# Second runs of an expert placed behind its first, with down weights requested by ScalarE

## The chip, the cores and the metric

The kernel runs on one core of a Trainium2 chip. The metric is the device time of one execution in microseconds (us). Four compute engines work from their own instruction streams: TensorE (PE: matmuls, PEld: its weight loads), VectorE (DVE), ScalarE (ACT) and GpSimd (POOL). SyncE (SP) only requests transfers here. Transfers that SP requests go through DMA queue q1, those that ACT requests through q10, and both are served by the same 16 DMA engines.

## The reference, cut to what matters

One layer of a decoder trunk: input projection, attention over a prompt and over a paged cache, a convolution branch, then a mixture of experts over 264 tokens (256 of the prompt, 8 samples). Only the last part is touched.

```
logits = x @ w_router + b_router                      # 264 x 32
top_logits, top_idx = top_k(logits, 4); top_w = softmax(top_logits)
for e in range(32):
    gu = x @ w_gate_up[e] + b_gate_up[e]              # 1024 -> 2048
    gate = minimum(gu[:, :1024], 7); up = clip(gu[:, 1024:], -7, 7)
    act = (up + 1) * gate * sigmoid(1.702 * gate)
    out = out + combine[:, e] * (act @ w_down[e] + b_down[e])   # 1024 -> 1024
```

An expert works only on the tokens that chose it, in runs of at most 64 (`CAP`). With the reference's inputs, experts 15 and 30 have 83 and 85 tokens and need a second run; the other thirty have 7 to 58 and need one.

## The kernel before

**Items and steps.** A run of one expert is an item. The 32 first runs are items 0 to 31, the second runs follow as items 32 and 33. PE works in steps: step i does the gate and up products of item i (`gate_up`, L863, eight pieces c = 0 to 7) and, in its second half, the down products of item i-1 (`down`, L881, four pieces k = 0 to 3). Between the pieces PE turns and scatters the results of item i-2 and gathers the tokens of item i+1 (`step`, L911). Steps 2 to 32 are a loop (L1007), step 33 stands behind it, and a tail does the last item's down products.

**Weights.** All expert weights come through `ring`, 12 places of 1 MB: places 0 to 7 hold the eight gate-up pieces of an item, places 8 to 11 its four down pieces. A gate-up piece is moved in rows of 8 KB, a down piece in rows of 4 KB. PE waits for a place with `full[place]` and counts each piece that it has used in `weights_used`, 12 a step.

**The order of the loads.** SP requests every piece through one queue (`load_chunk`, L344). Its loop (L394) asks for gate-up piece c of the next item when PE has used piece c of this one, and for down piece k when PE has used down piece k of the item before: the pieces stand in the queue in the order in which PE uses them, each requested 12 pieces ahead. Second runs load their expert's gate, up and down weights again (L407); the last item's down pieces go to places 0 to 3, requested as these come free (L410).

**ScalarE in a step.** ACT copies columns and rows, half of the gate-up sums, scales the gathered tokens, applies the sigmoid, and at the step's end copies the down sums out of PSUM (`copy_out`, L1206), which waits for the step's last down piece. It requests no weights.

**The list of items.** DVE counts the tokens of each expert and works out which experts need more runs (L1683 to L1705); ACT sends that through DRAM into `items` (L1229 to L1236). DVE reads an item's expert and chunk by a register load in each step (`item`, L1611).

Of the kernel before, what the change touches and what calls it, by code (L numbers as in the profile page):

```python
# [5 lines left out]
F32 = mybir.dt.float32  # L6
# [17 lines left out]
extras_loaded extras_stored pool_consts x_turned x_copied params_turned params_copied smp_products  # L24
# [8 lines left out]
acc_init extras_made items_ready b_turned b_copied pad_zeroed sel_ready selw_ready  # L33
# [6 lines left out]
def trunk_step(nc, x_prompt, x_sample, cache_k, cache_v, cache_logf, state_conv, page_table,  # L40
# [26 lines left out]
    extras_scratch = nc.dram_tensor("extras_scratch", [N_EXTRA + 2, 2], I32, kind="Internal").ap()  # L67
# [19 lines left out]
    with ExitStack() as ctx:  # L87
# [33 lines left out]
        items = sb("items", [1, LIST, 2], I32)  # L121
        extra_items = sb("extra_items", [P, 2], I32)
        n_extra_i = sb("n_extra_i", [1, 2], I32)
# [62 lines left out]
        flags, prefix = rt[:, 641:769], rt[:, 769:897]  # L186
        eidx = rt[:, 897:903]
# [8 lines left out]
        weight_sum, shift_1 = v_cols[:, 1216:1248], v_cols[:, 1248:1280]  # L196
        y_rows_1 = [h_nat[:, 0, :], proj[:, 5 * CH:5 * CH + D], h_nat[:, 2, :]]
# [43 lines left out]
        def loaded(place, i):  # L241

            before = 16 * (SEC + 3) if place < 4 else 32 * (K_USES + V_USES) if place < 8 else 32 * V_USES
            return i * 16 + (before if place < 4 else before + 16)

        @block.sync
        def _(sp):
# [107 lines left out]
            def load_down(e, place, i):  # L355
                for k in range(4):
                    sp.wait_ge(sem["weights_used"], (i - 1) * PLACES + (place + k + 1))
                    load_chunk(dn_v[bass.ds(e, 1), k, :, :, :].rearrange("o p t n -> (o p) t n"), place + k)

# [42 lines left out]
            def expert_of(i):  # L402
                return sp.value_load(items[0:1, bass.ds(i, 1), 0:1].rearrange("o a b -> o (a b)"),
                                     min_val=0, max_val=E - 1)
# [16 lines left out]
        def _(pool):  # L421
# [31 lines left out]
            nc.gpsimd.iota(items[:, :, :], pattern=[[1, LIST], [0, 2]], base=0, channel_multiplier=0)  # L453
# [6 lines left out]
            nc.gpsimd.memset(items[:, :, 1:2].bitcast(F32), 0.0)  # L460
# [47 lines left out]
        def _(pe):  # L508
# [354 lines left out]
            def gate_up(i, c, place):  # L863

                pe.wait_ge(full[place], loaded(place, i))
# [15 lines left out]
            def down(i, place, chunks, b=2):  # L881

                pe.wait_ge(sem["act_ready"], i)
                for k in chunks:
                    pe.wait_ge(full[place + k], loaded(place + k, i))
# [24 lines left out]

            def step(i, first=False, last=False):  # L911

                pe.wait_ge(sem["xg_ready"], i * KT + (1 if first else KT))
                pe.wait_ge(sem["gu_copied"], i * 2)
                gate_up(i, 0, 0)
# [3 lines left out]
                gate_up(i, 1, 1)  # L919
                if first:  # L920
                    pe.wait_ge(sem["wT_copied"], 1)
                    turn_last_tile()
                    gate_up(i, 2, 2)
                    pe.wait_ge(sem["yT_copied"], 8)
                    bias_down(range(0, 2))
                    gate_up(i, 3, 3)
                    bias_down(range(2, 4))
                    gate_up(i, 4, 4)
                    pe.wait_ge(sem["acc_init"], KT)
                else:  # L930
                    turn_columns(i - 2)
                    gate_up(i, 2, 2)
# [3 lines left out]
                    gate_up(i, 3, 3)  # L936
                    scatter(i - 2, range(2, 4))
                    gate_up(i, 4, 4)
# [5 lines left out]
                gate_up(i, 5, 5)  # L944
                gate_up(i, 6, 6)
                if not last:
                    turn_tokens(i + 1)
                gate_up(i, 7, 7)
                down(i, KT, range(0, 1))
                turn_gate_up(i + 1)  # L950
                down(i, KT, range(1, 4))
# [27 lines left out]
            pe.wait_ge(sem["items_ready"], 1)  # L979
            n_items = pe.value_load(items[0:1, LIST - 1, 0:1], min_val=0, max_val=N_EXTRA) + E  # L980
# [30 lines left out]
            down(n_items, 0, range(0, 1), 1)  # L1011
            turn_sums(1)
            turn_columns(n_items - 2)
            down(n_items, 0, range(1, 2), 1)
            scatter_rows(n_items - 2, False)
            turn_columns(n_items - 1)
            down(n_items, 0, range(2, 4), 1)
# [12 lines left out]
        def _(act):  # L1030
# [189 lines left out]
            def copy_columns(n):  # L1220
# [3 lines left out]

            copy_rows(0)
# [3 lines left out]
            act.wait_ge(sem["extras_made"], 1)  # L1229
            act.dma_start(extras_scratch, extra_items[0:N_EXTRA + 2, :]).then_inc(sem["extras_stored"], 16)  # L1230
            act.dma_start(items[0:1, LIST - 1, :], n_extra_i[:, :]).then_inc(sem["extras_loaded"], 16)
            act.wait_ge(sem["extras_stored"], 16)
            act.dma_start(items[0:1, E:E + N_EXTRA + 2, :], extras_scratch.unsqueeze(0))\
                .then_inc(sem["extras_loaded"], 16)
            act.wait_ge(sem["extras_loaded"], 32)
            act.sem_inc(sem["items_ready"], 1)  # L1236
# [3 lines left out]
            n_items = act.value_load(items[0:1, LIST - 1, 0:1], min_val=0, max_val=N_EXTRA) + E  # L1240
# [11 lines left out]
            copy_out(1, PLACES - 1)  # L1252
            with act.Fori(2, n_items - 1) as i:
# [5 lines left out]
                copy_out(i, PLACES - 1)  # L1259
            i = n_items - 1  # L1260
# [3 lines left out]
            copy_out(i, PLACES - 1)  # L1264
            copy_columns(n_items - 2)
# [17 lines left out]
        def _(dve):  # L1283
# [327 lines left out]
            def item(n):  # L1611
                e = dve.value_load(items[0:1, bass.ds(n, 1), 0:1].rearrange("o a b -> o (a b)"),
                                   min_val=0, max_val=E - 1)
                c = dve.value_load(items[0:1, bass.ds(n, 1), 1:2].rearrange("o a b -> o (a b)"),
                                   min_val=0, max_val=5)
                return e, c
# [65 lines left out]
            for c in range(4):  # L1682
                ts(flags[:, c * E:(c + 1) * E], counts, float(CAP * (c + 1)), None, ALU.is_gt)  # L1683
            fence()
            v.tensor_tensor_scan(prefix, flags, flags, 0.0, ALU.add, ALU.bypass)
            fence()
            dve.wait_ge(sem["gather_mm"], 1)
            one_hot(sel, 1, 0, False).then_inc(sem["sel_ready"], 1)

            ts(flags, prefix, kidx, None, ALU.is_le)  # L1690
            fence()
            v.tensor_reduce(eidx[:, 0:1], flags, X, ALU.add)
            fence()
            ts(eidx[:, 1:2], eidx[:, 0:1], float(E), None, ALU.is_ge)
            for c in range(2, 5):
                fence()
                stt(eidx[:, 1:2], eidx[:, 0:1], float(E * c), eidx[:, 1:2], ALU.is_ge, ALU.add)
            fence()
            stt(eidx[:, 2:3], eidx[:, 1:2], -float(E), eidx[:, 0:1], ALU.mult, ALU.add)
            fence()  # L1700
            v.tensor_copy(extra_items[:, 0:1], eidx[:, 2:3])
            ts(extra_items[:, 1:2], eidx[:, 1:2], 1.0, None, ALU.add)
            v.tensor_copy(n_extra_i[:, 0:1], prefix[0:1, 127:128])
            v.memset(n_extra_i[:, 1:2].bitcast(F32), 0.0)
            dve.drain().then_inc(sem["extras_made"], 1)  # L1705
# [12 lines left out]
            n_items = dve.value_load(items[0:1, LIST - 1, 0:1], min_val=0, max_val=N_EXTRA) + E  # L1718
# [121 lines left out]
```

## Time and profile before

| | us |
|---|---|
| median of 3 runs (1522.13 to 1525.75) | 1525.04 |
| the profiled execution | 1525.17 |
| its span, first to last instruction | 1523.4 |
| PE busy | 1437.7 (94%) |
| matmuls with gate-up weights (L870) | 516.4 |
| matmuls with down weights (L889) | 252.3 |

The experts' steps fill the last two thirds of the span: step 2 begins near 547 us and step 33 ends near 1493 us. The page's row on the DMA engines shows them busy at 0.9 or more in nearly every slice of that stretch, at 416 to 419 GB/s. A line of the chain of waits that names SPq L344 is SP standing in the request of a piece.

### The profile page before, as it was taken

To read this page: it belongs to the slowest core of one execution; us is meant where nothing else is said; L and a number is where in the kernel's file an instruction comes from. 1 tells how busy PE (TensorE), PEld (TensorE's weight loads), DVE (VectorE), ACT (ScalarE), POOL (GpSimd) and SP (SyncE) were. 2 spreads that over 40 slices of the span, in tenths; PEclk is the share of its full clock that TensorE was granted. 3 is DMA by queue.
4 is the path that set the end of the run, shared out by engine and by line. 5 is a ranking of instruction groups with operands and counts; after the bars stand their busy time and mean duration, and the time that the engine had idled before them with its cause. 6 is when DMAs were issued, how large, how long until landed. Compare 5 with 4: busy or idle time off the path is not lost.

```text
span 1523.4 us, 21891 instructions
## 1 busy us (share of the span) xinstructions
PE 1437.7 (94%) x6949; PEld 669.3 (44%) x6949; DVE 630.0 (41%) x1384; ACT 298.0 (20%) x746; POOL 93.1 (6%) x78
## 2 busy tenths in 40 slices
PE   8988899999999999999999999999999999999996
PEld 6766686445764333333333333333333333333332
DVE  0597979998234323332232323222322223232323
ACT  1202012445201121121121112112111211121111
POOL 2345520000000000000000000000000000000000
PEclk9999998899998999999999999999999999999998
DMA  9799995893932999999999999999999999999994
GB/s 286 233 355 379 369 302 233 335 383 110 353 111 111 342 387 417 417 418 418 417 418 418 418 416 418 419 418 416 419 418 417 416 419 419 416 417 419 418 415 183
DMA packets 152660, 551.97 MB, mean 362 GB/s; under 512 B 21734, under 2 KB 63263, under 8 KB 117788
## 3 DMA queue, kind: packets, MB, share of 16 engines
q1 hardware_dynamic: 151598, 549.09, 91.6%
q10 hardware_dynamic: 1022, 2.40, 0.4%
q8 instruction: 19, 0.31, 0.1%
q14 instruction: 21, 0.17, 0.0%
HBM read 548.00 MB, written 4.40 MB: 363 GB/s over the span
## 4 chain that ended last, share of the span: by engine, by line
PE 53%; DMA 18%; SPq 15%; DVE 6%; DVEq 4%; issue 2%; ACT 1%; POOL 1%; POOLq 0%; ACTq 0%
PE pb L870 19%; DMA ring<-in_w_gate_up 14%; SPq L344 14%; PE pb L533 9%; PE pb L889 7%; PE pb L819 4%; PE pb L853 3%; DVEq L1323 3%; DMA ring<-in_w_down 2%; PE pb L878 1%; PE pb L626 1%; DVE proj L1380 1%; DVEq L1289 1%; PE pb L725 1%; PE pb L843 1%
## 5 line engine op out<-in xcount | busy, mean ns | idle before, releaser
L870 PE MATMUL pb<-ring,v_nat 128*64 128x512 f32 x2176 | 516.4, 602 | 28.2 <-DMA ring<-in_w_gate_up 24.7
L870 PEld LDWEIGHTS pb<-ring,v_nat 128*64 128x64 f32 x2176 | 140.6, 137 | 308.2 <-issue 235.1
L889 PE MATMUL pb<-ring,proj 128*64 128x512 f32 x1088 | 252.3, 598 | 2.9 <-DMA ring<-in_w_down 1.5
L533 PE MATMUL pb<-xT,ring 128*128 128x264 f32 x1024 | 239.2, 396 | 15.5 <-DMA ring<-in_w_in 15.2
L533 PEld LDWEIGHTS pb<-xT,ring 128*128 128x128 f32 x1024 | 198.9, 195 | 54.3 <-issue 14.5
L1033 ACT COPY v_nat<-pb 128x512 f32<-128x512 f32 (+1 forms) x108 | 63.0, 586 | 624.3 <-PE pb L819 340.3
L889 PEld LDWEIGHTS pb<-ring,proj 128*64 128x64 f32 x1088 | 72.7, 136 | 151.8 <-issue 119.5
L1677 DVE TENSOR_TENSOR xT<-xT,pb 128x264 f32<-128x264 f32 x256 | 92.6, 424 | 95.1 <-PE pb L853 95.1
L1634 DVE COPY v_nat<-pb 128x512 f32<-128x512 f32 x34 | 23.5, 692 | 184.5 <-PE pb L870 184.5
L819 PE MATMUL pb<-proj,v_nat 128*64 128x512 f32 x408 | 94.7, 597 | 0.7 <-DVE v_nat L1570 0.7
L1625 DVE TENSOR_SCALAR lf<-asc 128x128 f32 (+1 forms) x102 | 28.8, 339 | 151.9 <-PE pb L860 151.9
L471 POOL TENSOR_TENSOR ring<-ring 128x1024 f32<-128x1024 f32 x32 | 82.0, 2566 | 93.0 <-DMA ring<-in_cache_k 36.6
L1183 ACT ACTIVATE v_nat<-pb,cpar 128x64 f32<-128x64 f32 x272 | 84.5, 425 | 1.2 <-PE pb L843 1.2
L1644 DVE TENSOR_TENSOR proj<-pb,asc 128x256 f32<-128x256 f32 x136 | 48.2, 417 | 76.0 <-PE pb L878 76.0
L853 PE MATMUL pb<-lf,v_nat 64*128 64x264 f32 x512 | 74.3, 409 | 0.0
L853 PEld LDWEIGHTS pb<-lf,v_nat 64*128 64x128 f32 x512 | 44.1, 186 | 55.6 <-DVE xT L1677 26.0
L1629 DVE TENSOR_SCALAR v_nat<-asc 128x64 f32 (+3 forms) x102 | 19.3, 246 | 118.7 <-PE pb L819 117.8
L1033 ACT COPY proj<-pb 128x264 f32 (+4 forms) x58 | 22.8, 400 | 191.4 <-PE pb L533 168.2
L1317 DVE TENSOR_REDUCE S_smp<-ring 128x1024 f32 x48 | 58.2, 1212 | 3.2 <-issue 3.2
L1380 DVE SCALAR_TENSOR_TENSOR proj<-proj,cw 128x255 f32<-128x255 f32 (+14 forms) x120 | 56.1, 471 | 2.1
L1657 DVE TENSOR_TENSOR proj<-proj 128x512 f32<-128x512 f32 x34 | 23.5, 692 | 77.6 <-PE pb L889 77.5
L819 PEld LDWEIGHTS pb<-proj,v_nat 128*64 128x64 f32 x408 | 29.1, 138 | 58.3 <-issue 56.7
(294 smaller groups left out, 969.7 us busy)
## 6 DMA issues: line engine op xcount, KB each, us to landing
ring<-in_w_gate_up SPq DMA_DIRECT2D x272, 1024.0 KB, 20.1
ring<-in_w_down SPq DMA_DIRECT2D x136, 1024.0 KB, 23.9
ring<-in_cache_k SPq DMA_DIRECT2D x64, 512.0 KB, 6.1
ring<-in_cache_v SPq DMA_DIRECT2D x64, 512.0 KB, 7.0
ring<-in_w_in SPq DMA_DIRECT2D x28, 1024.0 KB, 8.6
ring<-q_scratch SPq DMA_DIRECT2D x8, 512.0 KB, 8.2
ring<-in_w_attn_proj SPq DMA_DIRECT2D x4, 1024.0 KB, 10.6
ring<-in_w_out SPq DMA_DIRECT2D x4, 1024.0 KB, 12.4
```

The lines of the kernel that those rows point to most:

```text
L344: sp.dma_start(ring[:, place, :].rearrange("p (t n) -> p t n", t=2), src).then_inc(full[place], 16)
L471: nc.gpsimd.tensor_tensor(prodP[j % 2], ring[:, 4 + g // 2, (g % 2) * D:(g % 2 + 1) * D], qb[par], ALU.mult).then_inc(sem["prodP_full"], 1)
L533: last = mm(pb[m % 2][:, 0:TOK], w[:, k, (m % 2) * P:(m % 2 + 1) * P], src[:, k, :], start=(k == 0), stop=(k == KT - 1))
L819: last = mm(pb[3][half * CAP:(half + 1) * CAP, :], sel[:, t, :], y_rows_1[t][:, half * 512:(half + 1) * 512], start=t == 2, stop=t == 1)
L853: last = mm(pb[b][:, 0:TOK], out_sb[r, q * P:(q + 1) * P], selT[r, :], start=True, stop=True)
L870: last = mm(pb[b][half * CAP:(half + 1) * CAP, :], lhs, ring[:, place, c0:c0 + 512], start=c == 0, stop=c == KT - 1)
L889: last = mm(pb[b][half * CAP:(half + 1) * CAP, :], act_buf[:, 2 * k + t, :], ring[:, place + k, c0:c0 + 512], start=k == 0 and t == 0, sto ...
L1033: return nc.scalar.copy(out, in_)
L1183: last = nc.scalar.activation(xg[:, j, half * CAP:(half + 1) * CAP], bank(4, 4)[:, j, half * CAP:(half + 1) * CAP], ACT.Identity, bias=b_c ...
L1317: return v.tensor_reduce(S_smp[:, g, bass.ds(s * H, H)], prod.rearrange("p (h d) -> p h d", h=H), X, ALU.add)
L1380: stt(acc, proj[:, bass.ds(u0, SEQ - d)], w_d, acc, ALU.mult, ALU.add)
L1677: tt(accT[:, k, :], accT[:, k, :], pb[b][:, 0:TOK], ALU.add)\
```

## The change

Items are reordered: an expert's second run comes directly behind its first. The gate-up places are not loaded again for it; SP loads the gate-up weights of the next expert only when the second run uses the pieces (`first_item` gives the item number of an expert's first run). Every run still loads its down weights, but ACT asks for them now, all four pieces one behind the other after `copy_out`, also for the last item. The list of items is worked out on DVE, turned into a row by three small matmuls on PE behind the third gate-up piece of item 0, and copied into `items` by DVE; the way through DRAM is gone. PE reads the number of the expert (its visit) by a register load at the head of each step. The core of the diff:

```
@@ SP
+            sp.wait_ge(sem["items_ready"], 1)
             with sp.Fori(2, E) as e:
-                load_gate_up(e, e)
-                load_down(e - 1, KT, e)
-            sp.wait_ge(sem["items_ready"], 1)
-            n_extra = sp.value_load(items[0:1, LIST - 1, 0:1], min_val=0, max_val=N_EXTRA)
-            n_items = n_extra + E
...
-            with sp.If(n_extra):
-                with sp.Fori(E, n_items) as i:
-                    load_gate_up(expert_of(i), i)
-                    load_down(expert_of(i - 1), KT, i)
-            load_down(expert_of(n_items - 1), 0, n_items)
+                load_gate_up(e, first_item(sp, e))
@@ PE
+            def visit_of(i):
+                return pe.value_load(items[0:1, 2, bass.ds(i, 1)], min_val=0, max_val=E)
             def step(i, first=False, last=False):
+                now = 1 if first else visit_of(i)
...
-                gate_up(i, 0, 0)
+                gate_up(now, 0, 0)
...
                 gate_up(0, c, (8 + c) % 12)
+                if c == 2:
+                    pe.wait_ge(sem["list_made"], 1)
+                    pe.wait_ge(sem["yT_copied"], 6)
+                    for r in range(3):
+                        last = mm(pb[7][0:1, r * LIST:(r + 1) * LIST], list_cols[0:LIST, r:r + 1],
+                                  ident[0:LIST, 0:LIST], start=True, stop=True)
+                    last.then_inc(sem["list_mm"], 1)
@@ ACT
+            def load_down(i):
+                e = act.value_load(items[0:1, 0, bass.ds(i, 1)], min_val=0, max_val=E - 1)
+                for k in range(4):
+                    act.dma_start(ring[:, KT + k, :].rearrange("p (t n) -> p t n", t=2),
+                                  dn_v[bass.ds(e, 1), k, :, :, :].rearrange("o p t n -> (o p) t n"))\
+                        .then_inc(full[KT + k], 16)
...
-            act.wait_ge(sem["extras_made"], 1)
-            act.dma_start(extras_scratch, extra_items[0:N_EXTRA + 2, :]).then_inc(sem["extras_stored"], 16)
...
                 sigmoid(i + 1)
                 copy_out(i, PLACES - 1)
+                load_down(i)
```

On SP, the end of the loop over the experts. Before, the last gate-up piece of an item is followed by the four down pieces of the item before, each behind a wait of its own:

```order
L352 REGISTER_ALU
L344 ISA [waits weights_used]
L344 DMA ring<-in_w_gate_up 128x2048
L357 REGISTER_ALU
L344 ISA [waits weights_used]
L344 DMA ring<-in_w_down 128x2x1024
```

In the changed kernel the loop opens with a register load of the item number and closes behind the gate-up pieces:

```order
L246 TENSOR_LOAD proj
L246 ISA x2
L357 ISA
L349 ISA [waits weights_used]
L349 DMA ring<-in_w_gate_up 128x2048
```

The down pieces have left this queue, and with them its order by use. On ACT, the end of a step in the loop. Before, the copy of the down sums is the step's last work, and the next step's copy of columns (into `lf`) follows the branch:

```order
L1218 ACTIVATE proj<-proj 128x512 [waits gate_ready]
L1208 REGISTER_ALU
L1033 COPY v_nat<-pb 128x512 [waits weights_used]
L1253 ISA
L1253 COMPARE_AND_BRANCH
```

In the changed kernel a register load and the requests of the four down pieces (here the first two; the other two read alike) stand between the copy and the branch:

```order
L1219 ACTIVATE proj<-proj 128x512 [waits gate_ready]
L1209 REGISTER_ALU
L1034 COPY v_nat<-pb 128x512 [waits weights_used]
L1228 ISA
L1228 TENSOR_LOAD proj
L1228 ISA x2
L1230 ISA
L1230 DMA ring<-in_w_down 128x2x1024
```

All four requests now stand behind the one wait of the copy in front of them, which is for the step's last down piece.

## Rows read from the trace of the kernel before

**Rows 1.** Page, DMA issues: tensors, engine, operation, count, size, us to landing

```profile
ring<-in_w_gate_up SPq DMA_DIRECT2D x272, 1024.0 KB, 20.1
ring<-in_w_down SPq DMA_DIRECT2D x136, 1024.0 KB, 23.9
```

**Rows 2.** Chain of waits, early steps: start us, us, what

```profile
598.05 5.30 PE pb L889 x24
...
626.30 5.30 PE pb L889 x24
```

**Rows 3.** Chain of waits, later steps

```profile
1026.59 18.02 DMA ring<-in_w_gate_up
...
1068.23 4.95 SPq L344
...
1086.84 17.99 DMA ring<-in_w_gate_up
```

**Rows 4.** Stretches: span, busy of PE, PEld, DVE, ACT, POOL; clock, DMA, GB/s

```profile
517.00:785.00 268.00, 268.00 (x1319) 99.30 (x1320) 87.02 (x234) 47.93 (x120) 0.00 (x0) 1.00 1.01 410
...
1025.00:1265.00 240.00, 230.88 (x1110) 79.94 (x1108) 68.52 (x184) 41.20 (x104) 0.00 (x0) 1.00 1.02 418
```

**Rows 5.** PE in order of time, around one early step: start us, us, what

```profile
654.48 5.37 PE L889 MATMUL pb<-ring,proj 128*64 128x512 f32 x24
...
659.68 3.60 PE L870 MATMUL pb<-ring,v_nat 128*64 128x512 f32 x16
...
679.89 1.89 PE L889 MATMUL pb<-ring,proj 128*64 128x512 f32 x8
...
682.74 5.37 PE L889 MATMUL pb<-ring,proj 128*64 128x512 f32 x24
687.94 3.60 PE L870 MATMUL pb<-ring,v_nat 128*64 128x512 f32 x16
```

**Rows 6.** ACT in order of time, same step: [idle before <-releaser]

```profile
659.90 0.59 ACT L1033 COPY v_nat<-pb 128x512 f32<-128x512 f32 x1 [2.58 <-PE pb L889]
663.85 0.38 ACT L1033 COPY lf<-pb 128x264 f32<-128x264 f32 x1 [3.36 <-PE pb L860]
```

**Rows 7.** Line L344: ns min/median/max, first and last start us

```profile
L344 SPq DMA_DIRECT2D ring<-in_w_down x136: 368/3714/4962, 496.5 to 1483.5; - x136
...
DMA to landing us min/median/max: 4.7/20.7/26.7
```

**Rows 8.** Tile `items`: a register load on ACT, ns min/median/max

```profile
L1240 ACTq TENSOR_LOAD <-items x1: 494/494/494, 508.2 to 508.2; - x1
```

**Rows 9.** DMA queues from 124.5 to 126.0 us: packets, MB, share of 16 engines

```profile
q10 hardware_dynamic: 133, 0.48, 78.9%
q1 hardware_dynamic: 152, 0.14, 26.3%
```

**Rows 10.** DMA from 1085.3 to 1115.4 us, one later step

```profile
DMA packets 2240, 12.58 MB, mean 418 GB/s; under 512 B 192, under 2 KB 192, under 8 KB 1216
...
q1 hardware_dynamic: 2240, 12.58, 101.9%
```

**Rows 11.** All engines in order of time near 120 us

```profile
119.88 6.09 SPq L272 DMA_DIRECT2D ring<-q_scratch  x1
119.93 0.35 ACTq L1091 DMA_DIRECT2D out<-v_nat  x1
```

**Rows 12.** Stretches around an idle PE, columns as in rows 4

```profile
93.60:96.80 3.20, 0.00 (x0) 0.00 (x0) 2.25 (x2) 0.38 (x1) 2.37 (x2) 1.00 1.06 375
97.10:100.40 3.30, 3.30 (x8) 2.50 (x8) 3.13 (x4) 0.00 (x0) 0.00 (x0) 0.50 1.04 396
```

**Rows 13.** PE in order of time, end of step 33 and the tail

```profile
1491.50 1.94 PE L889 MATMUL pb<-ring,proj 128*64 128x512 f32 x8 [0.62 <-DMA ring<-in_w_down]
...
1502.67 3.65 PE L889 MATMUL pb<-ring,proj 128*64 128x512 f32 x16
```

**Rows 14.** PE in order of time, three small matmuls during item 0

```profile
507.63 0.50 PE L898 MATMUL pb<-ident,asc 128*32 128x128 f32 x3
```

More of the change, by code:

```diff
@@ L185, in trunk_step @@
         counts = rt[:, 609:641]
-        flags, prefix = rt[:, 641:769], rt[:, 769:897]
-        eidx = rt[:, 897:903]
+        flags = rt[:, 641:769].rearrange("p (c e) -> p c e", e=E)
+        more, ends, begun = rt[:, 769:802], rt[:, 802:835], rt[:, 835:868]
+        visit, expert, first, again, chunk = (rt[:, 868 + i:869 + i] for i in range(5))
+        list_cols = rt[:, 880:883]
         iota_f = asc[:, 904:1288]
@@ L244, in loaded, with first_item, last_item @@
             return i * 16 + (before if place < 4 else before + 16)
+        def first_item(engine, visit_no):
+            return engine.value_load(items[0:1, 3, bass.ds(visit_no, 1)], min_val=0, max_val=E + N_EXTRA) + 1
+        def last_item(engine):
+            return engine.value_load(items[0:1, 3, LIST - 2:LIST - 1], min_val=0, max_val=N_EXTRA) + E
         @block.sync
@@ L861, in turn_columns, with gate_up @@
                 last.then_inc(sem["selw_turned"], 1)
-            def gate_up(i, c, place):
-                pe.wait_ge(full[place], loaded(place, i))
+            def gate_up(visit_no, c, place):
+                pe.wait_ge(full[place], loaded(place, visit_no))
                 lhs = xg[:, c % 4, c // 4 * CAP:(c // 4 + 1) * CAP]
@@ L879, in turn_gate_up, with down @@
                 last.then_inc(sem["gu_turned"], 1)
-            def down(i, place, chunks, b=2):
+            def down(i, loads, chunks, b=2):
+                place = KT
                 pe.wait_ge(sem["act_ready"], i)
                 for k in chunks:
-                    pe.wait_ge(full[place + k], loaded(place + k, i))
+                    pe.wait_ge(full[place + k], loaded(place + k, loads))
                     for t in range(2):
@@ L918, in step @@
                     pe.wait_ge(sem["xg_ready"], i * KT + KT)
-                gate_up(i, 1, 1)
+                gate_up(now, 1, 1)
                 if first:
@@ L931, in step @@
                     turn_columns(i - 2)
-                    gate_up(i, 2, 2)
+                    gate_up(now, 2, 2)
                     pe.wait_ge(sem["selT_copied"], i - 1)
@@ L943, in step @@
                     gather(i + 1)
-                gate_up(i, 5, 5)
-                gate_up(i, 6, 6)
+                gate_up(now, 5, 5)
+                gate_up(now, 6, 6)
                 if not last:
                     turn_tokens(i + 1)
-                gate_up(i, 7, 7)
-                down(i, KT, range(0, 1))
+                gate_up(now, 7, 7)
+                down(i, i, range(0, 1))
                 turn_gate_up(i + 1)
-                down(i, KT, range(1, 4))
+                down(i, i, range(1, 4))
             def turn_last_tile():
@@ L979, in _ @@
             pe.wait_ge(sem["items_ready"], 1)
-            n_items = pe.value_load(items[0:1, LIST - 1, 0:1], min_val=0, max_val=N_EXTRA) + E
+            n_items = last_item(pe)
             step(1, True)
@@ L1009, in _ @@
             step(n_items - 1, last=True)
-            down(n_items, 0, range(0, 1), 1)
+            loads = n_items
+            down(n_items, loads, range(0, 1), 1)
             turn_sums(1)
             turn_columns(n_items - 2)
-            down(n_items, 0, range(1, 2), 1)
+            down(n_items, loads, range(1, 2), 1)
             scatter_rows(n_items - 2, False)
             turn_columns(n_items - 1)
-            down(n_items, 0, range(2, 4), 1)
+            down(n_items, loads, range(2, 4), 1)
             scatter_rows(n_items - 1, True)
@@ new lines, in _ @@
+            v.memset(more[:, 0:1], 0.0)
+            fence()
+            v.tensor_tensor_scan(ends, more, more, 0.0, ALU.add, ALU.bypass)
+            fence()
+            stt(ends, ends, float(1 - SLOT0), iota_f[:, 0:E + 1], ALU.add, ALU.add)
+            fence()
+            ts(begun, ends, kidx, None, ALU.is_le)
+            fence()
+            v.tensor_reduce(visit, begun, X, ALU.add)
+            tt(begun, begun, ends, ALU.mult)
+            fence()
+            v.tensor_reduce(first, begun, X, ALU.max)
@@ L1687, in _ @@
+            ts(again, visit, float(E), None, ALU.is_ge)
+            fence()
+            stt(list_cols[:, 0:1], again, -float(E), visit, ALU.mult, ALU.add)
+            stt(list_cols[:, 1:2], again, kidx, first, ALU.add, ALU.subtract)
+            v.tensor_copy(list_cols[:, 2:3], visit)
+            dve.drain().then_inc(sem["list_made"], 1)
             dve.wait_ge(sem["gather_mm"], 1)
             one_hot(sel, 1, 0, False).then_inc(sem["sel_ready"], 1)
-            ts(flags, prefix, kidx, None, ALU.is_le)
@@ L1691, in _ @@
[L1691 to L1705, printed above, removed]
+            ts(items[0:1, 3, 1:E + 2], ends[0:1, :], -1.0, None, ALU.add)
+            ts(items[0:1, 3, LIST - 2:LIST - 1], ends[0:1, E:E + 1], -float(E), None, ALU.add)
+            ts(items[0:1, 3, LIST - 1:LIST], more[0:1, E:E + 1], 1.0, None, ALU.add)
@@ L1707, in _ @@
+            dve.wait_ge(sem["list_mm"], 1)
+            v.tensor_copy(items[0:1, 0:3, :].rearrange("o a n -> o (a n)"), pb[7][0:1, 0:3 * LIST])
+            dve.drain().then_inc(sem["items_ready"], 1)
             dve.wait_ge(sem["exps_r"], 1)
```

57 lines of the change are left out of this document (23 added, 34 removed).

## The prediction

> **What bounds the kernel now.** I read the page's DMA issues first, then the chain of waits in order of time, then the stretches, then PE and ACT within one step, and last the DMA queues in short windows. The issues give the amount of work: 272 gate-up pieces and 136 down pieces, that is 34 items of 8 and 4 pieces, so both second runs reload everything [rows 1]. The chain has two regimes. Early it runs through PE alone and the same place of a step comes back after 626.30 - 598.05 = 28.25 us [rows 2]: the step is as long as its matmuls. Later it runs through gate-up transfers and through SP standing in requests, and returns after 1086.84 - 1026.59 = 60.25 us for two steps, 30.12 each [rows 3]. That is the rate of the transfers: one step moves 12.58 MB at 418 GB/s, 30.1 us, on DMA engines that are never free [rows 10], and PE has 9 us of gaps in 240 [rows 4]. The loads thus need 1.87 us a step more than PE. The first steps are paid out of the lead with which the ring starts, PE without a gap to 785 us [rows 4]; the others wait for DMA. Step 6 starts at 659.68 [rows 5], so step 2 four steps earlier, at 546.7; step 33 ends at 1491.50 + 1.94 = 1493.4 [rows 13]. These 947 us are nine steps of 28.25 and 23 of 30.12.
>
> Within a step PE reaches the first down piece 679.89 - 659.68 = 20.2 us after the start and the fourth, two pieces of 1.75 behind the second, at 682.74 + 3.5 - 659.68 = 26.5 us [rows 5]. These two numbers decide what follows.
>
> **The change part by part.**
>
> *Gate-up loads saved.* 16 pieces of 1.05 MB are not moved: 16.8 MB at 418 GB/s, 40 us of DMA time. The most that the path could gain from it is the whole of DMA's excess, 23 x 1.87 = 43 us, if later steps came back to 28.25.
>
> *Reordering.* The second runs become items 16 and 32 and the step count stays 34. In steps 15 and 31, the first runs, no gate-up place comes free, so only down pieces move (10 us of transfers in 28): DMA idles there, and the saved time is partly lost.
>
> *Down weights on ACT.* Before, a down piece is requested 12 pieces ahead and stands in the one queue in the order of use. After, all four are requested when the step has ended, and the fourth must be there 26.5 us later. ACT's copy starts 0.05 us after the last matmul (654.48 + 5.37 = 659.85 to 659.90 [rows 5, 6]). The register load takes 0.49 us [rows 8] and a few register operations, together some 0.7, beside the copy. A piece needs at least 4.7 us from request to landing [rows 7], 2.5 of them its own transfer, so 2.2 fixed. The four pieces alone would land at 0.05 + 0.7 + 2.2 + 10 = 13 us, well in time. But they are not alone: from the step's first pieces on, SP asks for the next item's eight gate-up pieces, and these are on the other queue. How do the DMA engines divide themselves between q1 and q10? The trace of before has one stretch with both queues full. From 124.5 to 126 us SP's queue carried the input projection in rows of 1 KB, ACT's queue the stored keys and values in rows of 4 KB: 152 packets against 133, 0.14 MB against 0.48, 26% of engine time against 79 [rows 9]. So rows alternate about one for one, whatever their size. Gate-up rows are of 8 KB and down rows of 4, so ACT would get 4 of every 12 KB, a third, and SP two thirds. The work stands in the same proportion, 8 pieces to 4. Both queues then finish together, after all 12.58 MB have moved: 30.1 us, and the fourth down piece lands at 0.05 + 0.7 + 2.2 + 30.1 = 33 us, 6.5 us after PE wants it. Its eight matmuls (1.75) end the step at 34.8, and only then are the next four requested. The lead of the ring can't help, since the request itself waits for the step's end. It is a closed loop of request, shared transfer and last matmuls.
>
> *The clock.* PE would stand still for some 6.5 us a step. Where it stood still from 93.6 to 96.8 us, the granted clock behind that was 0.50, the lower of its two levels (1.2 instead of 2.4 GHz), for 3.3 us [rows 12]. The eight matmuls behind the wait would take up to 1.75 us more; I take 1.2. The slow matmuls at the step's start lie in the slack. Step: 36.0 us.
>
> *Which steps.* Steps 2 to 33 are 32. Steps 15, 31 and 33 have no gate-up loads beside them and stay at 28.25; 29 are stretched. 29 x 36.0 + 3 x 28.25 = 1129 us against 947: +182.
>
> *The tail.* Before, the last item's matmuls on pieces 3 and 4 begin 1502.67 - 1493.4 = 9.3 us after step 33 ends and take 3.65 [rows 13]: done at 12.9. After, the last piece lands at 13 us, alone on the engines, and its matmuls end at 14.8: +2.
>
> *ACT.* Value load and four requests (0.38 each when the queue has room [rows 7]) fill about 2.8 us of the 3.36 that ACT waits for the next copy of columns [rows 6]: free as long as a request does not stand still. Of ACT's work behind, that copy is the first, PE's scatter waits for it, and each late us beyond the cover costs one.
>
> *The rest.* The three small matmuls cost about what three such cost elsewhere, 0.5 us [rows 14]. Their wait for DVE's list can cost nothing (DVE has some 3 us before PE gets there) or 1 us. PE's register load per step, 0.5 to 0.7 us, is run by a sequencer that works ahead of the matmuls and costs nothing; without that cover it would be at most 0.7 x 32 = 22, within the slack of a stretched step. SP's register load stands ahead of a wait. POOL loses two writes of `items` in its start.
>
> Sum, against the profiled execution (1525.17, within 0.2 us of the median): 1525.2 + 182 + 2 + 0.5 = 1710.
>
> **The rivals.**
>
> 1. *The same loop with a larger share for ACT.* With a share f the fourth piece lands at 3 + 10/f. At 0.40 that is 28 us, and with 1.75 for the matmuls the loop is no longer than the transfers' 30.1. At 0.36 the step is 32.5: 29 x 32.5 + 85 - 947 = +80, 1608 with the tail. For it: in [rows 9] q1 also carried small rows, so that the alternation is not clean. Between: 1550 to 1675.
>
> 2. *Even shares in bytes (f of 0.40 or more), a result on the other side.* Down pieces land in time, the loop does not bind, DMA's total does. Five steps (15, 16, 31 to 33) take 28.25. If the lead carries none of the other 27: 27 x 30.12 + 5 x 28.25 = 955, +8, 1535 with the tail. If it carries ten before step 15 and all behind 16 but four: 25 x 28.25 + 7 x 30.12 = 917, -30, 1498. Early requests of four pieces push gate-up pieces back, so a lead of four or five steps in each stretch is nearest: 14 x 28.25 + 18 x 30.12 = 938, -9, 1519. It decides from f = 0.40 on. The Trainium skill (DMA: Bandwidth & Descriptors, Queues, rings and completion order) says that a DMA engine takes turns between its queue rows by packets, typically of about 9 to 17 descriptors. If a packet is a whole piece's share of one engine, turns are even in bytes and this rival holds. By that rule the projection's shares, larger than the stores', would have had most of the engine time near 125 us; the trace shows them with the smaller part [rows 9].
>
> 3. *ACT stands in its requests.* SP's requests of down pieces took 3.7 us in the median because its queue was full [rows 7]. At that price ACT is held 15 us, the copy of columns is 11 us late, of which 6.5 lie in slack: another 4.5 x 29 = 130, some 1840. Against it: while SP stood 6.09 us, ACT issued in 0.35 [rows 11], so room is counted by queue, and ACT's four pieces are half of what SP had outstanding (a landing of 20 to 24 us is eight pieces or more [rows 1]).
>
> 4. *The second runs do not keep their weights* (the visit number stalls, or loads come again). That would give two more stretched steps, +16, 1726, inside the forecast's range.
>
> **How the numbers follow.** Forecast 0.72, own range 1675 (no loss of clock, 29 x 1.2 less) to 1755 (the full 1.75 and q1 favoured, about 1.5 more a step); rival 1: 0.12; rival 2: 0.13; rival 3: 0.03; rival 4 is counted with the forecast. The range 1550 to 1755 holds the forecast and rival 1, 0.84 less the edges: about 0.8. A measurement of this kernel tells 0.3% (4.6 us) from no change. Of rival 2, 0.08 fall under 1520.5, 0.03 within 4.6 us, 0.02 above. Faster 0.08, same 0.03, slower 0.89.
>
> **What would show it.** Right: in a step between 2 and 14 PE waits about 6 us for the fourth down piece and a little for the third, none for gate-up pieces; the step is 35 to 37 us, and 28 in steps 15 and 31; DMA is idle for the last 4 or 5 us of a step; in a window 5 to 25 us into a step q1 moves twice the bytes of q10; the granted clock drops once a step. Wrong: equal bytes on both queues and steps of 28 to 31 us (rival 2); requests on ACT of over 1 us (rival 3); waits for `items` at a step's head; waits for gate-up pieces.

## The result, and the profile after

| | before | after |
|---|---|---|
| median (us) | 1525.22 | 1579.77 (1570.89 to 1581.47, 4 runs) |
| ratio, 95% interval | | 1.0350 (1.0309 to 1.0392) |
| profiled execution, its span | 1525.17, 1523.4 | 1578.63, 1576.9 |

Slower, as forecast, but by 55 us and not by 185, and faster than the forecast's own range (1675 to 1755). The page of the changed kernel, matmul groups, queues and issues (they answer to [rows 1, 10]; the group's columns are line, engine, operation, tiles, count, busy us, mean ns, and behind the second bar the idle time before it and what ended it):

```profile
L858 PE MATMUL pb<-ring,v_nat 128*64 128x512 f32 x2176 | 518.9, 609 | 1.3 <-ACT v_nat L1184 1.3
L878 PE MATMUL pb<-ring,proj 128*64 128x512 f32 x1088 | 271.5, 637 | 63.9 <-DMA ring<-in_w_down 63.9
...
q1 hardware_dynamic: 113390, 393.89, 64.0%
q10 hardware_dynamic: 36893, 140.82, 22.8%
...
ring<-in_w_gate_up SPq DMA_DIRECT2D x256, 1024.0 KB, 12.3
ring<-in_w_down ACTq DMA_DIRECT2D x132, 1024.0 KB, 14.6
```

PE no longer waits for gate-up pieces at all. It waits 63.9 us for down pieces, and the down matmuls, the same 1088, are busy for 271.5 us instead of 252.3: some run at the lower clock. 16 gate-up pieces have gone from the issues.

The chain of waits in order of time (start us, us, what), two neighbouring passages, which answer to [rows 2, 3]:

```profile
709.75 27.33 DMA ring<-in_w_down
737.12 2.79 PE pb L878 x8
739.91 4.28 PE pb L858 x16
...
763.70 5.32 PE pb L878 x24
771.48 27.47 DMA ring<-in_w_down
798.99 3.21 PE pb L878 x8
```

The chain goes from ACT's last request through the fourth down piece to its eight matmuls, but not once a step: it comes back after 771.48 - 709.75 = 61.7 us, which is two steps. PE in order of time shows them (it answers to [rows 5]; in brackets the idle time):

```profile
737.12 2.79 PE L878 MATMUL pb<-ring,proj 128*64 128x512 f32 x8 [3.30 <-DMA ring<-in_w_down]
739.70 4.49 PE L858 MATMUL pb<-ring,v_nat 128*64 128x512 f32 x16
...
763.63 5.37 PE L878 MATMUL pb<-ring,proj 128*64 128x512 f32 x24
768.83 3.60 PE L858 MATMUL pb<-ring,v_nat 128*64 128x512 f32 x16
...
798.99 1.51 PE L878 MATMUL pb<-ring,proj 128*64 128x512 f32 x4 [3.47 <-DMA ring<-in_w_down]
```

The step that begins at 739.70 has no wait; the steps before and behind it wait over 3 us for the fourth piece. Read so from step 1 to step 33, 13 of the 32 distances between the first down products of neighbouring steps are 33 to 36 us (34.8 in the mean), and the rest 28 to 30, but for the last (26.5, as step 33 gathers no tokens).

**Where the 53.5 us of span went.** Step 2 starts at 548.64 (546.7 before). Step 33 ends at 1534.33 + 5.37 = 1539.7 (1493.4 before). So the 32 steps take 991.1 us instead of 947: +44. The start gives +2, within what the kernels below show for the same start (537 to 544 us for the first down product). What is left is the tail, 37.2 us instead of 30.0, +7:

```profile
1534.33 5.37 PE L878 MATMUL pb<-ring,proj 128*64 128x512 f32 x24
1545.74 3.68 PE L878 MATMUL pb<-ring,proj 128*64 128x512 f32 x8 [6.05 <-DMA ring<-in_w_down]
...
1556.36 3.65 PE L878 MATMUL pb<-ring,proj 128*64 128x512 f32 x16
```

PE stands 6.05 us for the first piece of the last item, and its eight matmuls then take 3.68 instead of the usual 1.94.

**Why every second step.** Stretches of the DMA queues (packets, MB, share of 16 engines): a stretched step from ACT's last request to its end, 709.8 to 740; then the first part of a short step, 742.6 to 746.4; then its middle, 747 to 763:

```profile
q1 hardware_dynamic: 1156, 8.42, 67.0%
q10 hardware_dynamic: 1088, 4.19, 34.7%
...
q10 hardware_dynamic: 391, 1.54, 100.4%
q1 hardware_dynamic: 2, 0.02, 1.0%
...
q1 hardware_dynamic: 599, 4.38, 65.5%
q10 hardware_dynamic: 601, 2.33, 36.2%
```

With both queues full, rows alternate one for one and ACT gets the forecast third, now seen in this kernel and not only in [rows 9]. But the short step starts with q10 alone, for some 4 us, in which one and a half pieces move. SP in order of time says why:

```profile
742.66 4.43 SPq L349 DMA_DIRECT2D ring<-in_w_gate_up  x3
```

SP asks for its first piece 3 us into the step, when PE has used one, and its rows begin to move only near 746.4. Its queue was empty until then, because the stretched step before had lasted long enough to move everything. In the short step it is the other way round: 28 us at 418 GB/s carry 11.8 MB, less than the 12.58 that the two queues hold, so that SP's last pieces are still moving when the next step starts, and ACT has company from its first row. The queues behind that start (768.83), from 768.9 to 773 us:

```profile
q1 hardware_dynamic: 211, 1.47, 86.2%
q10 hardware_dynamic: 55, 0.23, 13.4%
```

ACT's requests are cheap, as the forecast took them (ns min/median/max of line L1230):

```profile
L1230 ACTq DMA_DIRECT2D ring<-in_w_down x132: 379/385/887, 549.6 to 1542.4; - x132
```

### The profile page after: what moved, and what is told of

Read it like the earlier page. It is cut to its first block, busy times and chain, and to the rows that moved or that the text cites. A ratio compares the mean times of both kernels' runs of the same rounds, so it can differ in the third digit from the quotient of the medians.

```text
span 1576.9 us, 22129 instructions
## 1 busy us (share of the span) xinstructions
PE 1454.4 (92%) x6955; PEld 679.3 (43%) x6956; DVE 632.5 (40%) x1389; ACT 298.0 (19%) x747; POOL 91.2 (6%) x76
## 4 chain that ended last, share of the span: by engine, by line
PE 50%; DMA 32%; DVE 6%; DVEq 4%; ACTq 2%; issue 2%; SPq 2%; ACT 1%; POOL 0%; POOLq 0%
DMA ring<-in_w_down 30%; PE pb L858 16%; PE pb L878 11%; PE pb L521 8%; PE pb L807 3%; DVEq L1328 3%; PE pb L841 2%; ACTq L1230 2%; DVE proj L1385 1%; DVEq L1294 1%; PE pb L866 1%; PE pb L614 1%; DVE proj L1391 1%; PE pb L713 1%; DVE S_smp L1322 1%
## 5 line engine op out<-in xcount | busy, mean ns | idle before, releaser
L878 PE MATMUL pb<-ring,proj 128*64 128x512 f32 x1088 | 271.5, 637 | 63.9 <-DMA ring<-in_w_down 63.9
L858 PEld LDWEIGHTS pb<-ring,v_nat 128*64 128x64 f32 x2176 | 147.9, 140 | 279.6 <-issue 276.5
L878 PEld LDWEIGHTS pb<-ring,proj 128*64 128x64 f32 x1088 | 76.0, 143 | 218.0 <-issue 133.6
L1637 DVE COPY v_nat<-pb 128x512 f32<-128x512 f32 x34 | 23.5, 692 | 181.1 <-PE pb L858 181.1
L1660 DVE TENSOR_TENSOR proj<-proj 128x512 f32<-128x512 f32 x34 | 23.5, 692 | 151.6 <-PE pb L878 151.5
```

## The experiments

Theory A: the DMA engines take rows of the two queues in turn; ACT's third of the time delays the fourth piece, unless ACT's pieces have moved alone for a while. The rival, theory B: the requests are late by themselves, all four behind the step's last matmul, whatever the shares. All runs in one table; the last two columns are read from PE in order of time, between the first down products of neighbouring steps.

| kernel | us | ratio to before, 95% interval | steps over 30.5 us | mean step |
|---|---|---|---|---|
| before | 1525 to 1526 | | 0 of 32 | 29.5 |
| after | 1579.8 | 1.0350 (1.0309 to 1.0392) | 13 | 31.0 |
| down_rows_8k | 1520.2 | 0.9962 (0.9948 to 0.9976) | 6 | 29.2 |
| gate_up_rows_4k | 1547.2 | 1.0134 (1.0118 to 1.0151) | 11 | 30.0 |
| down_rows_2k | 1716.3 | 1.1241 (1.1222 to 1.1260) | 29 | 35.3 |
| down_rows_2k_split | 1754.7 | 1.1508 (1.1480 to 1.1536) | 29 | 36.5 |
| before_act | 1590.4 | 1.0426 (1.0409 to 1.0443) | 15 | 31.4 |
| kept_all_sp | 1500.5 | 0.9837 (0.9818 to 0.9856) | 0 | 28.8 |
| gate_up_quarter | 1487.3 | one run | 0 | 28.2 |
| gate_up_held | 1540.6 | 1.0103 (1.0075 to 1.0131) | 10 | 29.9 |
| down_asked_early | 1533.2 | 1.0039 (1.0015 to 1.0063) | 9 | 29.8 |
| down_asked_late | 1759.3 | 1.1554 (1.1510 to 1.1598) | 29 | 36.6 |

### The size of a row: down_rows_8k, gate_up_rows_4k

```diff
-    dn_v = w_down.rearrange("o e (k t p) n -> (o e) k p t n", p=P, t=2)
+    dn_v = w_down.rearrange("o e (k p t) n -> (o e) k p t n", p=P, t=2)
```

> The changed kernel, but each partition takes two neighbouring rows of w_down, so that a down piece moves in rows of 8 KB instead of 4 KB (the rows then meet other rows of the activations: the down products are of other pairs). Same bytes, same requests at the same places. Theory A (the DMA engines take one row of each queue in turn, and ACT's third of the time is what makes the fourth piece late): turns become even in bytes, a shared down piece takes two pieces' time, 5.0 us instead of 7.2, and the fourth lands some 23 us after the step's start, ahead of PE's 26.5. No waits for down pieces in the loop; what is left of the loss is DMA's own 30.1 us a step in part of the steps: 1500 to 1535 us. Theory B (the late request alone, all four behind the step's last matmul, whatever the turns): no change, 1575 to 1583.

1520.2 us: 60 below the changed kernel, with the same bytes and the same requests in the same places. Theory B falls. The waits, and the queues from 728 to 742 us:

```profile
L858 PE MATMUL pb<-ring,v_nat 128*64 128x512 f32 x2176 | 516.5, 606 | 25.0 <-DMA ring<-in_w_gate_up 23.5
L878 PE MATMUL pb<-ring,proj 128*64 128x512 f32 x1088 | 250.5, 602 | 5.7 <-DMA ring<-in_w_down 5.7
```

```profile
q1 hardware_dynamic: 405, 2.96, 50.8%
q10 hardware_dynamic: 408, 2.95, 50.6%
```

Even in rows and so even in bytes. In the loop no down piece is waited for (the 5.7 us are one wait, the tail's); the 23.5 us for gate-up pieces are DMA's own excess.

From the other side, each gate-up piece in two requests of half rows:

```diff
-                    load_chunk(gate_up(e, c), c)
+                    for h in range(2):
+                        cols = slice(FF * h, FF * (h + 1))
+                        sp.dma_start(ring[:, c, cols], gu_v[bass.ds(e, 1), c, :, cols].rearrange("o p n -> (o p) n"))\
+                            .then_inc(full[c], 16)
```

> The changed kernel, but SP asks for each gate-up piece from item 2 on as two halves, so that it moves in rows of 4 KB instead of 8 KB; down pieces as they are. The same test from the other side. Theory A: turns become even in bytes, waits for down pieces go, 1500 to 1540 us (SP's 16 requests a step of 0.4 us fit in its idle time). Theory B: 1575 to 1583. If smaller rows cost the engines time themselves, both rates fall: the rate in a shared window would be under 410 GB/s, and the time up to 1560.

1547.2: the waits for down pieces went too (5.6 us, the tail's), as theory A says, but 7 us above its range, with a longer wait for gate-up pieces. The group as above; then the stretch from 640 to 940 us of down_rows_8k and of this run, in the columns of [rows 4]:

```profile
L864 PE MATMUL pb<-ring,v_nat 128*64 128x512 f32 x2176 | 519.6, 608 | 47.2 <-DMA ring<-in_w_gate_up 45.6
```

```profile
640.00:940.00 300.00, 291.64 (x1420) 105.45 (x1418) 87.66 (x236) 51.36 (x130) 0.00 (x0) 0.99 1.01 422
640.00:940.00 300.00, 276.87 (x1357) 100.01 (x1357) 83.36 (x223) 51.11 (x129) 0.00 (x0) 1.00 1.03 410
```

The DMA engines are full in both runs, but with rows of 4 KB on both queues they move 410 GB/s and with rows of 8 KB 422. At these rates the 12.58 MB of a step take 30.7 us and 29.8. Over the 29 steps that load gate-up pieces this is an estimated 25 of the 27 us between the two runs: the smaller rows cost time themselves, which the expectation had held possible. SP also stands in its requests (ns min/median/max):

```profile
L360 SPq DMA_DIRECT2D ring<-in_w_gate_up x480: 332/904/4122, 516.9 to 1474.6; - x160
```

That is 0.9 us in the median and up to 4.1, where I had taken 16 requests a step at 0.4 us for granted. As the engines stay full, it is not shown that this costs time.

### A smaller share: down_rows_2k, down_rows_2k_split

```diff
+                    for h in range(2):
+                        c = slice(512 * h, 512 * (h + 1))
+                        act.dma_start(ring[:, KT + k, :].rearrange("p (t n) -> p t n", t=2)[:, :, c],
+                                      dn_v[bass.ds(e, 1), k, :, :, c].rearrange("o p t n -> (o p) t n"))\
+                            .then_inc(full[KT + k], 16)
```

> The changed kernel, but ACT asks for each down piece as two halves of 512 columns, so that it moves in rows of 2 KB instead of 4 KB. Theory A: ACT gets one fifth while SP has work, a shared piece takes up to 12.5 us until SP's eight have moved, the second and third pieces are late too, and SP never leaves the engines to ACT at a step's start; all steps but 15, 31 and 33 are 34 to 36 us: 1630 to 1700. Theory B: no change but ACT's eight requests instead of four (0.4 us each, 1.6 us later): 1575 to 1610.

1716.3, a little above the expected range, but for another reason. The waits of PE (us in total, times, longest), and ACT's requests in one step:

```profile
PE pb L841 <- ACT lf L1034: 159.1, 30, 6.0
...
PE pb L878 <- DMA ring<-in_w_down: 6.2, 1, 6.2
```

```profile
733.33 9.83 ACTq L1232 DMA_DIRECT2D ring<-in_w_down  x8
743.59 0.38 ACT L1034 COPY lf<-pb 128x264 f32<-128x264 f32 x1 [10.43 <-issue]
```

No down piece is late. ACT stands in its eight requests of 256 rows for 9.8 us, the copy of columns behind them is late, and PE waits for that: the prediction's third rival, made true by twice the requests, and with them twice the rows. Whoever had looked at the time alone would have taken it for theory A. So once more, with piece 3's two requests behind that copy:

```diff
                 copy_columns(i - 2)
+                load_down(i - 1, range(3, 4))
...
-                load_down(i)
+                load_down(i, range(0, 3))
```

> The kernel with 2 KB down rows again, without what spoilt it: there ACT stood 5 to 6 us in the eighth of its requests, the copy of columns behind it was late, and PE waited for that copy (159 us) instead of for down pieces (6 us). Now ACT asks for pieces 0 to 2 at the step's end (six requests) and for piece 3 (two requests) behind the copy of columns, with nothing urgent behind it. Theory A: ACT's queue has about 23% of the engines' time while SP's has work (in the run before: 20 to 23% with 8 KB rows beside 2 KB rows), a down piece then takes 11 to 12 us, so the second and third land late and the fourth lands when all has moved; PE waits for down pieces in nearly all steps but 15, 31 and 33, over 80 us in total, for the copy of columns under 15 us; steps 34 to 36: 1640 to 1710 us. If rows do not set the shares, the time is within 10 us of the changed kernel's 1579 and the alternation of short and long steps stays.

1754.7, 45 above the expected range, and now by down pieces: 198.5 us of PE's waits, and the copy of columns is no longer among them. From 740 to 762 us the shares are these; under them the wait and what follows it (PE in order of time):

```profile
q1 hardware_dynamic: 987, 7.17, 78.2%
q10 hardware_dynamic: 986, 1.92, 22.9%
```

```profile
764.17 6.04 PE L878 MATMUL pb<-ring,proj 128*64 128x512 f32 x16 [6.72 <-DMA ring<-in_w_down]
770.04 3.60 PE L858 MATMUL pb<-ring,v_nat 128*64 128x512 f32 x16
```

The third piece comes 31.7 us after the step's start (732.47), and sixteen matmuls behind it at the lower clock take 6.04 us: 37.5 a step. I had expected the wait in front of eight.

### The head start: gate_up_held, down_asked_late, down_asked_early

Two edits of when a request is made, in the changed kernel:

```diff
-                    sp.wait_ge(sem["weights_used"], (i - 1) * PLACES + (c + 1))
+                    sp.wait_ge(sem["weights_used"], (i - 1) * PLACES + (min(c + 3, 7) + 1))
```

> The changed kernel, but SP waits two uses longer before each request: for piece c of the next item it waits until PE has used piece c+2 of this one (two more, at most the eighth). Nothing else differs; the gate-up pieces are asked for 5 to 6 us later. Theory A, with SP's empty queue at a step's start as the reason that every second step is not stretched: ACT's pieces move alone for 5 us longer, about two pieces, in each step whose start finds SP's queue empty, and SP's rest lasts longer into others; the waits get fewer or shorter: 1510 to 1555 us. If the fourth piece is late whatever SP does: 1575 or more, and slower if PE comes to wait for gate-up pieces.

1540.6. SP asks later, no byte is saved, and it is 39 us faster than the changed kernel: the waits for down pieces shrink to 44.6 us, 10 steps are stretched, and PE waits for no gate-up piece.

```diff
                 copy_columns(i - 2)
+                load_down(i - 1)
                 copy_rows(i + 1)
...
                 copy_out(i, PLACES - 1)
-                load_down(i)
```

> The changed kernel, but ACT asks for the four down pieces one copy later, behind the copy of columns of the next step (about 3.9 us after the step's start instead of right at it); only the last item's four stay where they are. SP's first gate-up request of a step is then in the queue before ACT's four. Theory A with the head start (a short step is one in whose start ACT's pieces move alone for about 4 us, because SP's queue has run empty): there is no short step left, the alternation of 28 and 33 to 36 us goes, PE waits for down pieces in all steps but 15, 31 and 33, and each is near the 36 us of the forecast or up to 2 longer: 1690 to 1760 us. If the alternation has another cause (the clock, PE's own rhythm), it stays, and the late requests add at most their 3.9 us to the 16 stretched steps and 2 to the others: 1640 to 1680 us with PE waiting long in every second step.

1759.3. The alternation is gone: 29 steps are stretched, all of 2 to 32 but 15 and 31. PE in order of time, two neighbouring steps, first and third piece:

```profile
719.42 1.89 PE L878 MATMUL pb<-ring,proj 128*64 128x512 f32 x8
...
729.00 3.68 PE L878 MATMUL pb<-ring,proj 128*64 128x512 f32 x8 [4.80 <-DMA ring<-in_w_down]
...
755.92 1.89 PE L878 MATMUL pb<-ring,proj 128*64 128x512 f32 x8
...
766.44 3.68 PE L878 MATMUL pb<-ring,proj 128*64 128x512 f32 x8 [5.18 <-DMA ring<-in_w_down]
```

3.9 us later per request cost 180 us, 5.6 for each of the 32 steps, because no step that loads gate-up pieces is short any more. Lateness alone, with the alternation left, was expected to give 1640 to 1680; so the short steps do hang on ACT's head start.

The opposite, requests as soon as each piece is used:

```diff
                 for k in range(4):
+                    act.wait_ge(sem["weights_used"], i * PLACES + (KT + k + 1))
                     act.dma_start(ring[:, KT + k, :].rearrange("p (t n) -> p t n", t=2),
...
+                load_down(i)
                 copy_out(i, PLACES - 1)
-                load_down(i)
```

> The changed kernel, but ACT asks for each down piece of the next item as soon as PE has used that piece of this one, ahead of the copy of the down sums: the first three requests come 5.2, 3.5 and 1.7 us earlier, the fourth where it was. Theory A: ACT's queue starts up to 5 us earlier and so has moved most of a piece more by the step's end (2 MB where it is alone); the fourth lands 2.5 to 5 us earlier, the waits of 3.3 to 6 us mostly go: 1510 to 1550 us. If the fourth request's own lateness counts (its way from request to landing), nothing changes: 1575 to 1583.

1533.2: 36.1 us of waits for down pieces are left and 9 stretched steps, mostly with two short ones between them. But the fourth request did not stay where it was: it now comes 0.2 us behind the step's last matmul instead of 2.4, since neither the copy nor the register load stands ahead of it. The first three come about 3 us earlier, and 7 to 9 where PE had waited for the fourth piece. So this run shows what earlier requests are worth, and not the head start apart from the fourth request; gate_up_held, which moves no request of ACT's, shows that.

### The two halves of the change: before_act, kept_all_sp

The kernel before with ACT's requests alone:

```diff
@@ SP
-                load_down(e - 1, KT, e)
@@ ACT
                 copy_out(i, PLACES - 1)
+                load_down(i)
```

> The kernel before with one part of the change alone: down pieces are asked for by ACT behind copy_out, all four one behind the other, into places 8 to 11, the last item's too; the order of the items, the list and the reloading of second runs stay. If the loop of request, shared transfer and last matmuls sets the steps (theory A), reloading costs only what the two steps that were 28.25 us become, 0 to 8 us each: 1579 to 1600 us. If the bytes set the time, the 16 pieces that are moved again cost their 40 us: near 1620. If the new order or the list on PE and DVE is what costs, this kernel is near 1525.

1590.4, as theory A says: against the changed kernel the reloading of 16 pieces costs 11 us, not the 40 of its transfers.

The other half, with all requests in SP's one queue:

```diff
+            with sp.Fori(2, n_items) as i:
+                is_new = entry(2, i, E) - entry(2, i - 1, E)
+                with sp.If(is_new):
+                    load_gate_up(entry(0, i, E - 1), i)
+                load_down(entry(0, i - 1, E - 1), KT, i)
+            load_down(entry(0, n_items - 1, E - 1), 0, n_items)
```

> The other part of the change alone: second runs directly behind the first, gate and up weights kept, the list by PE and DVE as in the changed kernel; but SP asks for all pieces in one queue in the order of use, down pieces as in the kernel before (the last item's into places 0 to 3). If the move of the down weights to ACT is the whole loss, this kernel is faster than the one before, by a part of the 40 us of transfers that are not made, since DMA idles in steps 15 and 31 and the lead is then at most 12 pieces: 1490 to 1512 us, steps of 28.25 in about half of the places that took 30.1. If the new order, the list or the register loads on PE and SP cost something themselves: 1520 or more.

1500.5, ratio 0.9837 (0.9818 to 0.9856): the version that beats both kernels. So the new order and the list cost nothing that shows, and the whole loss is ACT's. Stretches, in the columns of [rows 4]:

```profile
550.00:780.00 230.00, 230.00 (x1133) 83.63 (x1131) 69.47 (x187) 41.47 (x105) 0.00 (x0) 1.00 1.02 418
800.00:925.00 125.00, 120.23 (x578) 41.35 (x576) 35.10 (x94) 21.13 (x53) 0.00 (x0) 1.00 1.02 418
955.00:1240.00 285.00, 284.97 (x1403) 103.65 (x1401) 86.52 (x233) 51.74 (x131) 0.00 (x0) 1.00 1.02 418
1265.00:1400.00 135.00, 129.88 (x627) 45.05 (x625) 38.30 (x105) 21.44 (x54) 0.00 (x0) 1.00 1.02 418
```

DMA is as full as before, and PE has no gap from 955 to 1240: the second run in step 15 refills the ring's lead, which lasts for some ten steps. Where the prediction counted 23 steps of 30.1 us, nine are left.

### Without the contention: gate_up_quarter

> The changed kernel, but SP moves only half of the columns of each gate-up piece from item 2 on (512 KB of 1 MB, the gate half; the rest of a place keeps old data, so the products with it are not the reference's). Same requests, less on SP's queue, rows of 4 KB. Theory A: turns are even and SP's queue is empty after 4 MB, so ACT's pieces land 15 to 22 us after the step's start; all steps are 28.25 us and the time is the measured 1579 less the stretching, 87 us summed over the steps of the trace: 1488 to 1497. If ACT's requests, the list or PE's register loads cost something of their own, it stays above that by as much.

It moved 256 KB of each gate-up piece, a quarter and in rows of 2 KB, not the half that the expectation names. 1487.3, and all steps 28.25 but the last (26.1): ACT's requests, PE's register loads and the list have no price of their own in the loop. Its matmul groups:

```profile
L859 PE MATMUL pb<-ring,v_nat 128*64 128x512 f32 x2176 | 510.2, 600 | 1.3 <-ACT v_nat L1185 1.3
L879 PE MATMUL pb<-ring,proj 128*64 128x512 f32 x1088 | 248.7, 599 | 5.9 <-DMA ring<-in_w_down 5.9
```

## Why the prediction was right in direction and wrong in size

- **What bounds before; the gate-up loads saved.** Held. kept_all_sp shows the saving by itself, 25 us of the at most 43.
- **Down weights on ACT, the share.** Held: a third, 34.7% against 67.0, row for row. Rival 2 needed shares even in bytes. The rule of the Trainium skill that was weighed there (DMA: Bandwidth & Descriptors, Queues, rings and completion order: turns by packets of some 9 to 17 descriptors) gives even bytes only if a turn takes a whole piece's share of an engine; the trace's 599 packets against 601 in 16 us, with the bytes 4.38 to 2.33, speak against that. Where rows are made even (down_rows_8k) the time is 1520.2, beside the 1519 that rival 2 gave for even shares.
- **Which steps: this step failed.** "Both queues then finish together, after all 12.58 MB have moved ... the fourth down piece lands at ... 33 us", for 29 steps: that takes SP's queue to have rows at every step's start. A step that is stretched to 35 us has emptied it, SP cannot ask before PE has used a piece, and in the next step ACT's pieces move alone for 4 us; the fourth lands 25 to 27 us after the start (the wait is gone, or nearly) and the step is near 28.25. 13 steps are stretched instead of 29: 16 x 7.75 = 124 of the 138 us by which the loop's +182 was too large. The sentence "the lead of the ring can't help" looked at the request and not at the other queue's emptiness. down_asked_late, which takes the head start away, has the forecast's count of 29.
- **The size of a stretched step.** 34.8 in the mean instead of 36.0: 13 x 1.2 = 16 us, of which the other steps, a little longer than 28.25, give 2 back. Pieces beside SP's land 7.2 us apart and the fourth 30 to 32 us after the start, not 33, since ACT's four need not wait for SP's last. The wait is 3.1 to 5.3 us, 4.2 in the mean of the 13, not 6.5.
- **The clock.** Right in kind, too small in size; with the wait too long, the two errors partly cancel in the 36.0. Granted clock behind the wait of 3.30 us, columns as in [rows 12]:

```profile
737.10:740.70 3.60, 3.58 (x12) 1.16 (x14) 0.69 (x1) 0.59 (x1) 0.00 (x0) 0.63 0.96 398
```

  The lower of the two levels for part of it: 2.79 us instead of 1.94 for the eight matmuls, 4.49 instead of 3.60 for the next sixteen, together 1.7 where I took 1.2. In the mean of the 13 stretched steps it is 1.4 and 0.7, 2.1 together. I placed the second part in slack; in a short step there is none, and 739.70 to 768.83 is 29.1 us.
- **The tail.** +7 instead of +2. I asked when the last piece lands; PE stood at the first one, 6.05 us, and the tail's work comes behind that.
- **ACT, the small matmuls, the register loads.** Held (0.385 us a request; gate_up_quarter). The rival of ACT standing was no part of this kernel, but is near: twice the requests for each piece, and with them twice the rows, bring it about (down_rows_2k).
- **Rival 1** has its number (1550 to 1675 holds the result, and so does the wide range) and not its reason: the share is no larger than a third.

## What to carry to other kernels

A second request queue does not only save its engine's issue time: it gives up the order of use, and the engines then divide themselves by rows, so the queue with the smaller rows gets less, whichever transfer is more urgent. Before a closed loop of request, transfer and last use is charged to every step, ask what state a stretched step leaves for the next: here it emptied the rival queue, and so 124 of the 182 us forecast for the loop did not come. And check in the trace that a run which hits its number hits it by the wait that was meant (down_rows_2k did not).

## What the runs showed of the hardware

- Rows of two hardware queues alternate one for one at any pair of sizes tried: 8 KB beside 4 gives 67 and 34.7% of the engines' time, 8 beside 8 gives 50.8 and 50.6, 4 beside 4 gives 49.8 and 52.9, 8 beside 2 gives 78.2 and 22.9. The Trainium skill (DMA: Bandwidth & Descriptors, Issuing engines are not separate DMA queues) says that several issuing engines only save issue time, since all transfers run on the same engines and interleave; here the interleaving itself was worth 60 us between rows of 4 and of 8 KB.
- A first request beside a full second queue is slow to begin: asked for at 742.66, no more than two of SP's packets had moved by 746.4. In all 16 steps of the changed kernel in which SP's queue was empty, its first rows moved 3.5 to 3.9 us after the request; ACT's first rows, on nearly free engines, 1.0 to 1.1 us after theirs. A lone piece needs 4.7 us from request to landing [rows 7], an estimated 2.5 of them its transfer (1.05 MB at 418 GB/s).
- A queue seems to take only so much at a time, counted in rows or in requests and not in bytes: SP stood up to 4.1 us with rows of 4 KB, ACT up to 6.4 in requests of 256 rows of 2 KB, while four requests of the same 256 rows a step pass in 0.385 us each. Which of the two it counts, and the number, was not tried.
